# Rows of gates and of the final norm's weights, made beside other work and applied in the norm

**Trace summary.** One profiled execution on the slowest core, in us unless ns is written; L12 is line 12 of the kernel. 1 busy time (PEld: TensorE's weight loads), 2 busy tenths in 40 slices (PEclk: granted clock), 3 DMA queues, 4 the chain that ended last, 5 costly groups with the idle time before them and its releaser, 6 DMA issues. The chain is left out here.

```text
span 2477.8 us, 31681 instructions
## 1 busy us (share of the span) xinstructions
PE 2001.5 (81%) x13087; PEld 1097.3 (44%) x13087; DVE 649.1 (26%) x1770; ACT 437.6 (18%) x821; POOL 81.8 (3%) x87
## 2 busy tenths in 40 slices
PE   6978987877799999999399967777777475768874
PEld 4853654567333333333285743222222264645542
DVE  1271037933101010101436430000000246341112
ACT  2141014722010000000215220000000044111110
POOL 0000000000000000000100000000000000011111
PEclk9988989998799999999699979999999787879998
DMA  8401269943599999999620139999999822149996
GB/s 288 103 18 50 70 226 377 408 144 113 209 388 372 411 375 393 386 395 394 217 102 1 52 130 421 421 420 418 421 419 419 303 76 70 69 200 410 410 400 244
DMA packets 178345, 665.42 MB, mean 269 GB/s; under 512 B 19948, under 2 KB 63761, under 8 KB 141332
## 3 DMA queue, kind: packets, MB, share of 16 engines
q1 hardware_dynamic: 163128, 625.49, 64.8%
q0 software_dynamic: 10944, 23.09, 2.6%
q10 hardware_dynamic: 4124, 14.72, 1.5%
HBM read 653.78 MB, written 26.23 MB: 274 GB/s over the span
## 5 line engine op out<-in xcount | busy, mean ns | idle before, releaser
L2322 PE MATMUL PS<-ring,AREA 128*64 128x512 f32 x1792 | 415.5, 606 | 128.4 <-DMA ring<-moe_w_down_in 38.2
L2062 PE MATMUL PS<-ring,AREA 128*32 128x512 f32 x4608 | 507.9, 596 | 0.5 <-DMA ring<-moe_w_up_in 0.5
L132 PE MATMUL PS<-ring,AREA 128*128 128x256 f32 (+2 forms) x1496 | 326.9, 381 | 8.9 <-PEq L88 8.1
L132 PEld LDWEIGHTS PS<-ring,AREA 128*128 128x128 f32 x1496 | 282.7, 190 | 51.7 <-issue 12.8
L2322 PEld LDWEIGHTS PS<-ring,AREA 128*64 128x64 f32 x1792 | 142.8, 139 | 364.4 <-issue 346.5
L2062 PEld LDWEIGHTS PS<-ring,AREA 128*32 128x32 f32 x4608 | 144.2, 110 | 326.7 <-issue 319.8
L132 PE MATMUL PS<-AREA 128*64 128x128 f32 (+5 forms) x616 | 129.3, 374 | 25.1 <-PEq L88 22.1
L2335 PE MATMUL PS<-ring,AREA 128*64 128x256 f32 x1024 | 119.9, 387 | 22.5 <-DMA ring<-w_gate_in 13.3
L132 PE MATMUL PS<-AREA,ring 128*128 128x512 f32 (+1 forms) x336 | 115.8, 506 | 1.8 <-PEq L88 1.1
L557 PE MATMUL PS<-IDENT,AREA 128*128 128x128 f32 x248 | 42.8, 349 | 86.4 <-PEq L88 86.4
L2335 PEld LDWEIGHTS PS<-ring,AREA 128*64 128x64 f32 x1024 | 82.7, 139 | 50.5 <-issue 16.4
(11 more groups left out here) (364 smaller groups left out, 1631.2 us busy)
## 6 DMA issues: line engine op xcount, KB each, us to landing
ring<-moe_w_gate_in SPq DMA_DIRECT2D x128, 1024.0 KB, 8.6
ring<-moe_w_up_in SPq DMA_DIRECT2D x128, 1024.0 KB, 10.5
ring<-moe_w_down_in SPq DMA_DIRECT2D x128, 1024.0 KB, 8.7
ring<-ada_w_in SPq DMA_DIRECT2D x48, 1024.0 KB, 10.1
ring<-w_gate_in SPq DMA_DIRECT2D x32, 1024.0 KB, 10.0
ring<-w_up_in SPq DMA_DIRECT2D x32, 1024.0 KB, 10.4
ring<-w_down_in SPq DMA_DIRECT2D x32, 1024.0 KB, 10.3
ring<-w_ada_in SPq DMA_DIRECT2D x24, 1024.0 KB, 12.1
```

Source lines behind the costliest of these rows:

```text
L132: ins = pe.matmul(out, left, right, start=first and i == 0, stop=last and i == len(pairs) - 1, skip_group_check=True)
L2062: ins = pe.matmul(K.PS[32 * j:32 * j + 32, bank, :], left[:, k, b * P + 32 * j:b * P + 32 * j + 32], w[i // 2][:, i % 2, half * 512:half * ...
L2322: ins = pe.matmul(K.PS[i * C:i * C + C, first_bank + half, :], left[:, (2 * c + k) * P + i * C:(2 * c + k) * P + i * C + C], pair[i][:, k, ...
```

**Timings so far.**

| what | value |
|---|---|
| median of three runs | 2481.75 us (2473.71 to 2492.87) |
| the profiled execution | 2479.57 us, span 2477.8 us |
| TensorE busy | 2001.5 us (81%) |
| VectorE busy | 649.1 us (26%) |
| ScalarE busy | 437.6 us (18%) |
| 1267 to 1295 us, k, v projection | TensorE busy 27.86 of 28.00 us, clock 1.00, DMA share 0.22 |
| 1393 to 1408 us, around the first `spread` | clock 1.00 |
| 1440 to 1900 us, experts of layer 1 | DMA share 0.95, 393 GB/s |
| 2109 to 2113.4 us, recurrence's norm | TensorE busy 3.75 us, clock 0.50 |
| 2118.3 to 2123.2 us, the third `spread` | TensorE busy 3.75 us, clock 0.62 |
| 2123.2 to 2127 us, output projection | TensorE busy 3.72 us, clock 1.00 |

**Task.**

```python
def rms_norm(x, g):
    xf = x.astype(F32)
    y = xf * lax.rsqrt(jnp.mean(xf * xf, axis=-1, keepdims=True) + EPS)
    return (y * g.astype(F32)).astype(x.dtype)

# first_block, for each of two layers (256 latents x, 256 context tokens xc)
    h = rms_norm(x, norm_mix_g[layer]) * (1.0 + sc1) + sh1
    ...                                   # layer 1: windowed attention with q, k, v projections
    x = x + g1 * y                        # g1: one row of 1024, the same for all tokens
    h2 = rms_norm(x, norm_ffn_g[layer]) * (1.0 + sc2) + sh2
    f = routed_moe(...)                   # 16 experts, two for each token
    x = x + g2 * f
return rms_norm(x, final_norm_g)          # end of first_block
# the second block then has attention beside a linear recurrence, whose outputs
# are normed, projected, multiplied by its own g1, and 32 experts
```

**Modification.**

`spread` goes. `row_pieces` gives its three parts apart: the scaled identity blocks, the products with ones, and the copies. The gate of the windowed attention is made in the k, v projection (blocks on VectorE, products on TensorE ahead of the second chunk, copies on ScalarE) and kept in a place of its own; that projection uses six banks in place of eight. The gate of the second block is made in the recurrence's norm (blocks on VectorE ahead of its work, copies on ScalarE after its root). The final weight row is made in "outputs by token" (blocks and copies on ScalarE). The final norm scales and multiplies by the weight in one VectorE instruction for each tile, writing `X` in place, where VectorE and ScalarE had scaled one tile each and a phase after `spread` multiplied.

```diff
@@ -479,7 +479,7 @@
             settle_modulation(K, v, layer, bias, gains, sections)
 
 
-def normalise(K, tiles, width, source, scaled, groups=1, beside=None):
+def normalise(K, tiles, width, source, scaled, groups=1, beside=None, gain=None):
 
 
 
@@ -505,7 +505,10 @@
             v.wait_ge(root.sem, root.at(1))
             v.reciprocal(K.STAT[:, 0:n], K.STAT[:, 0:n]).then_inc(scales.sem, scales.up())
             v.wait_ge(scales.sem, scales.at(1))
-            if groups == 1:
+            if gain is not None:
+                for i, t in enumerate(tiles):
+                    v.scalar_tensor_tensor(scaled(t), source(t), K.STAT[:, i:i + 1], gain, ALU.mult, ALU.mult)
+            elif groups == 1:
                 for i, t in list(enumerate(tiles))[0::2]:
                     v.tensor_scalar(scaled(t), source(t), K.STAT[:, i:i + 1], None, ALU.mult)
             else:
@@ -529,7 +532,7 @@
 
             act.wait_ge(sums.sem, sums.at(1))
             act.activation(K.STAT[:, 0:n], K.STAT[:, 0:n], ACT.Sqrt).then_inc(root.sem, root.up())
-            if groups == 1:
+            if groups == 1 and gain is None:
 
                 act.wait_ge(scales.sem, scales.at(1))
                 for i, t in list(enumerate(tiles))[1::2]:
@@ -605,31 +608,6 @@
         return ins
 
     turn(K, tiles, KT, lambda t, k: K.YN[:, t, k * P:k * P + P], drain, feed=2 if normed else 0)
-
-
-def spread(K, source, out):
-
-    diag, own = K.counted("diagonals"), K.counted("bank_filled")
-    with K.phase("spread") as block:
...
 def spread_beside(K, section, streams, scratch, banks):
@@ -660,11 +638,35 @@
     return {"tensor": tensor, "scalar": scalar}
 
 
-def gated_residual(K, tiles, YT, section, spread_before=False):
-
-    streams = (0, 1) if len(tiles) == 4 else (0,)
-    for s in () if spread_before else streams:
-        spread(K, lambda k, s=s: K.MOD[:, 8 * section + k, s:s + 1], K.GB[:, s, :])
+def row_pieces(K, name, source, scratch, banks, out):
+
+
+    diag, done = K.counted(f"{name}_diagonals"), K.counted(f"{name}_rows")
+    scratch = scratch.rearrange("p a n -> p (a n)")
+
+    def diagonals(eng):
+        for k in range(KT):
+            scaled_copy(K, eng, scratch[:, k * P:k * P + P], K.IDENT[:, :], source(k)).then_inc(diag.sem, diag.up())
+
+    def sums(pe):
+        for k in range(KT):
+            pe.wait_ge(diag.sem, diag.at(k + 1))
+            ins = pe.matmul(K.PS[:, banks[k // 4], (k % 4) * P:(k % 4) * P + P], K.ONES[:, :],
+                            scratch[:, k * P:k * P + P], start=True, stop=True, skip_group_check=True)
+            if k % 4 == 3:
+                ins.then_inc(done.sem, done.up())
+
+    def copies(eng):
+        for b in range(2):
+            eng.wait_ge(done.sem, done.at(b + 1))
+            copy(K, eng, out[:, b * 512:b * 512 + 512], K.PS[:, banks[b], :])
+
+    return diagonals, sums, copies
+
+
+def gated_residual(K, tiles, YT, section, gates=None):
+
+    gates = K.GB if gates is None else gates
     own = K.counted("vector_step")
 
     def product(pe, w, bank, c, o):
@@ -677,7 +679,7 @@
         cols = slice(c * CHUNK_COLS, (c + 1) * CHUNK_COLS)
         half = (c * len(tiles) + o) % 2
         tmp = K.SQ[:, half * CHUNK_COLS:(half + 1) * CHUNK_COLS]
-        v.tensor_tensor(tmp, bank[:, 0:CHUNK_COLS], K.GB[:, s, cols], ALU.mult).then_inc(own.sem, own.up())
+        v.tensor_tensor(tmp, bank[:, 0:CHUNK_COLS], gates[:, s, cols], ALU.mult).then_inc(own.sem, own.up())
         v.wait_ge(own.sem, own.last())
         return v.tensor_tensor(K.X[:, t, cols], K.X[:, t, cols], tmp, ALU.add)
 
@@ -1351,11 +1353,15 @@
             engine=lambda c, o: "va"[o % 2])
     def turned_by_place(v):
         axial(K, v, LAT, lambda t: row(2 * t), 16)
-        wait_drained(K, v, LAT, 8)
+        wait_drained(K, v, LAT, 6)
         axial(K, v, LAT, lambda t: K.LF[:, t, :], 8)
 
+    diagonals, sums, copies = row_pieces(K, "gate", lambda k: K.MOD[:, 16 + k, 0:1], K.AREA[:, 42:44, :], (6, 7),
+                                         K.ODD_GATES[:, 0, :])
     project(K, "k, v", 2, 4, lambda pe, w, bank, c, o: product(pe, w, bank, o), drain_kv,
-            engine=lambda c, o: "a", beside=({"at": 2, "vector": turned_by_place},))
+            engine=lambda c, o: "a", banks=6,
+            beside=({"at": 0, "vector": diagonals}, {"at": 1, "tensor": sums, "scalar": copies},
+                    {"at": 2, "vector": turned_by_place}))
     turn(K, LAT, 8, lambda t, k: row(2 * t)[:, k * P:k * P + P],
          lambda eng, bank, k: copy(K, eng, QT[:, k, 0:256], bank[:, 0:256]))
     turn(K, (0, 1, 2, 3), 4, lambda t, g: K.LF[:, t, g * P:g * P + P],
@@ -1741,15 +1747,19 @@
 
     sums, root = K.counted("square_sums"), K.counted("roots")
     R = K.SQ[:, 0:256]
-    with K.phase("recurrence's norm") as block:
+    diagonals, gate_sums, copies = row_pieces(K, "gate", lambda k: K.MOD[:, 16 + k, 0:1], K.AREA[:, 20:22, :], (1, 2),
+                                              K.GB[:, 0, :])
+    with K.phase("recurrence's norm and the gate's rows") as block:
         @block.tensor
         def _(pe):
 
             ins = products(pe, K.PS[:, 0, 0:256], [(K.ONES[:, :], H_[:, j, :]) for j in range(4)])
             ins.then_inc(sums.sem, sums.up())
+            gate_sums(pe)
 
         @block.vector
         def _(v):
+            diagonals(v)
             v.wait_ge(sums.sem, sums.at(1))
             v.tensor_scalar(R, K.PS[:, 0, 0:256], 1.0 / 512, EPS, ALU.mult, ALU.add).then_inc(root.sem, root.up())
             v.wait_ge(root.sem, root.at(2))
@@ -1763,6 +1773,7 @@
         def _(act):
             act.wait_ge(root.sem, root.at(1))
             act.activation(R, R, ACT.Sqrt).then_inc(root.sem, root.up())
+            copies(act)
 
 
 def ranks_below(K, v, own, s, n, groups, out):
@@ -2618,7 +2629,7 @@
     else:
         quad_experts(K, NT, E, F, C, rows, H2, ACC)
     dmas = E * C // P
-    outputs_by_token(K, NT, rows, dmas, 1 + len(clear))
+    outputs_by_token(K, NT, rows, dmas, 1 + len(clear), label == 1)
     overflow(K, HT, tiles, E, F, weights, rows, label)
     K.arrived["rows_written"] += 16 * NT
     if NT == 4:
@@ -2635,12 +2646,20 @@
     return tuple(rows(a, 8).rearrange("p (t a) n -> p t (a n)", a=2) for a in (0, 24))
 
 
-def outputs_by_token(K, NT, rows, dmas, zeros):
+def outputs_by_token(K, NT, rows, dmas, zeros, final_gain):
 
     first, second = by_token(rows)
     streams = 2 if NT == 4 else 1
     diag, own = K.counted("diagonals"), K.counted("bank_filled")
+    diagonals, sums, copies = row_pieces(K, "gain", lambda k: K.col("final", 1, k), rows(20, 2), (4, 5),
+                                         K.GB[:, 1, :])
     with K.phase("outputs by token; gates") as block:
+        if final_gain:
+            @block.scalar
+            def _(act):
+                diagonals(act)
+                copies(act)
+
         @block.gpsimd
         def _(g):
             if NT == 4:
@@ -2677,6 +2696,8 @@
                                     tmp[s][:, k * P:k * P + P], start=True, stop=True, skip_group_check=True)
                     if k % 4 == 3:
                         ins.then_inc(own.sem, own.up())
+            if final_gain:
+                sums(pe)
 
 
 def overflow(K, HT, tiles, E, F, weights, rows, label):
@@ -2868,6 +2889,7 @@
         K.ST = take(52, 6).rearrange("p (d i) n -> p d i n", d=2)
         K.OUTB = take(12, 4)
         K.GB = take(16, 4).rearrange("p (s a) n -> p s (a n)", s=2)
+        K.ODD_GATES = take(40, 2).rearrange("p (s a) n -> p s (a n)", s=1)
         K.IDENT, K.ONES, K.STRICT = (K.sb(n, [P, P]) for n in ("IDENT", "ONES", "STRICT"))
         K.MASKS = K.sb("MASKS", [P, 1 + len(LEVELS), P], U8)
         K.MASKS32 = take(52, 4).rearrange("p a n -> p (a n)")[:, 0:(1 + len(LEVELS)) * P].rearrange(
@@ -2985,7 +3007,7 @@
             yield "diff"
             hgrn2(K, HT, YT)
             yield "hgrn"
-            gated_residual(K, all_tiles, YT, 2, spread_before=True)
+            gated_residual(K, all_tiles, YT, 2)
             modulated(K, 1, all_tiles, HT)
             yield "mix0"
             K.beside_experts = lambda v: settle_modulation(K, v, 1, "ada_b1", ("mix1", "ffn1"))
@@ -2995,18 +3017,13 @@
             modulated(K, 0, all_tiles, HT)
             window_attention(K, HT, YT)
             yield "swa"
-            gated_residual(K, LAT, YT, 2)
+            gated_residual(K, LAT, YT, 2, gates=K.ODD_GATES)
             modulated(K, 1, LAT, HT)
             yield "mix1"
             K.beside_experts = lambda v: settle_modulation(K, v, 2, "ada_b2", ("norm1", "norm2"))
             experts(K, HT, LAT, 16, 1024, CAP[1], (0, 16), route_first, [G(n, 1) for n in first_moe], 1)
-            normalise(K, LAT, D, lambda t: K.X[:, t:t + 1, :], lambda t: K.YN[:, t:t + 1, :])
-            spread(K, lambda k: K.col("final", 1, k), K.GB[:, 0, :])
-            with K.phase("final norm's gain") as block:
-                @block.vector
-                def _(v):
```

(4 more changed lines are left out.)

**Effect.** Change in run time: -0.67%.

The changed kernel takes 2465.97 us (median of 13 runs, 2461.85 to 2472.41) where the kernel before takes 2481.75 us (13 runs, 2473.71 to 2494.92). The ratio is 0.9933 with a 95% interval of 0.9915 to 0.9951. That is 16.6 us less (0.0067 x 2481.75), with an interval of 12.2 to 21.1 us.

The account below looks back on a forecast made before the run. Where the change acts, it held no engine or transfer full; each `spread` stands alone on the path. 3.5 - 2.0 + 6.5 + 5.2 - 2.0 = 11.2 us less gives 2470.5 us, range 2460 to 2481 us.

Parts of the forecast that it names:

- within 1%: Whole kernel: a time within 1% of the kernel before, given 95%; faster by over 1% had 3%, slower 2%.
- The final norm: From the scaling to the next norm: two VectorE instructions of 1.28 us and a 0.35 us boundary remain, 6.5 us go.
- The second block's gate: Between the recurrence's norm and the second block's output projection: only `spread` stands on the path, so 5.2 us go.
- The step that failed: Second block's output projection: starting sooner, some first products may run at TensorE's half clock, which costs 2 us.
- The first gate: Windowed attention's gate: 3.5 us go before the output projection; sums on full TensorE in the k, v projection return 2.05 us.
- Time saved ahead of the experts: Experts run at the weight queue's rate but start once the projection frees slots, so time saved earlier should reach the end.
- Six banks for eight: In the k, v projection: part of the strongest opposing case, where costs take back all gains and layout adds 5 us, 2487 us.

**Why the prediction came out right, and where it missed.**

The main cause of the gain: three stretches of work that stood alone on the path between two phases were taken off it. In each of them VectorE, TensorE and VectorE again had worked in turn, while the other engines and the weight queue stood still (DMA share 0.01, 0.00 and 0.01). With the profiles' own lengths the three come to 3.0 + 6.6 + 5.2 = 14.8 us, inside the measured 12.2 to 21.1 us. The change with the two gates alone measured 7.2 us less than the kernel before (2.2 to 12.2 us), and with the final norm alone 7.7 us less (2.5 to 12.9 us); together 14.9 us beside 16.6 us. These intervals leave room for an interplay of some microseconds, and what makes up the last 1.8 us isn't shown.

- **The total.** Forecast were 11.2 us less, 2470.5 us, within 2460 to 2481. Measured were 2465.97 us, 16.6 us less by the ratio. The time lies in the range, the direction and "within 1%" hold, and the centre was too cautious by 4.5 us. Both misses below, 2.0 us for the clock and 1.3 to 1.8 us at the first gate, go that way.
- **The final norm: 6.5 us forecast, 6.60 us measured.** From the scaling to the next norm it went from 9.42 to 2.82 us, and in all four kernels with the changed norm it is 2.82 us. One fused instruction for each tile cost 1.24 us, against 0.75 and 1.15 us side by side on two engines; that loses 1.3 us in the norm and saves the product of 2.36 us, the `spread` and two phase boundaries. The weight row was done at 1963.56 us, 2.0 us before the first gather was issued. The Trainium skill's page "VectorE: DVE Perf Modes", in "Rules for kernel authors", says to minimise the number of operations in a chain on this engine, rather than to fuse for speed; the trace agrees on the number of operations: for each tile one instruction of 1.24 us took the place of a scaling (0.75 us on VectorE) and a product (1.18 us).
- **The second block's gate: 5.2 us forecast, 5.19 us measured** from the norm's start to the projection's, 13.72 to 8.53 us; it was 14.06 us with the final norm alone changed, and 8.83 us with the two gates alone changed, so the gain lies between 4.9 and 5.5 us. The blocks ran under the norm's own matmuls and the copies under VectorE's last instructions.
- **The step that failed: 2 us for a later rise of the clock.** The forecast let the clock rise when it had risen before (at 2123 us, it said; the profile shows 2122.0), so that a projection that starts sooner would meet half clock. The clock rose sooner too. In the kernel before, and with the final norm alone changed, TensorE was idle for 5.1 us between the norm's products and the gate's sums, and the clock rose 12.4 and 12.7 us after the norm's first product. With the sums right behind the norm's products it rose 4.3 to 5.9 us after it in all four kernels, always ahead of the projection, and it was full as the projection began. The profile of the changed kernel had another dip instead: the clock fell 0.7 us into the projection, and its first tile took 5.41 us in place of 3.73. The three other kernels with the same gate in the norm didn't have it (3.73 us each). Two of them had longer idle gaps ahead of the projection, but their clock had risen 1.5 us sooner; the third had six more products in the gap. What decides it is not shown; as a cost that every run pays, the term was wrong. The Trainium skill's page "TensorE: Matmul & The Clock Gate", in "What's actually happening", says that the gate's activity window is free-running and does not start anew with the kernel; two kernels with the same code in the norm, in which the clock rose 4.3 and 5.8 us after the same product, agree with that.
- **The first gate: 3.5 - 2.0 = 1.5 us forecast, 2.8 to 3.3 us measured.** Both terms were sized about right: the lone phase cost 3.49 us, and the sums on the full TensorE cost 1.79 us. What was missed is a third term. With the sums in the k, v projection the attention behind it ran for less time at half clock, and came out 1.1 to 1.6 us shorter, in three profiles of three (97.68 to 97.72 us against 98.83, 98.83 and 99.29 us). TensorE's busy time in it fell from 95.50 to 94.38 us, and the mean granted clock over its first 25 us was 0.80 in one profile with the separate phase and 0.86 in one without. Whether the added activity caused that or the shifted start was not tried.
- **Time saved ahead of the experts reaches their end**, as forecast, though the DMA share is 0.95 in them: from the windowed attention's output projection to the final norm the kernels with the separate gate phase took 583.23 to 586.04 us, and those without 583.70 to 586.31 us.
- **Six banks for eight** cost nothing that shows: in the profile with the two gates alone the second run of matmuls in the projection lasted 13.98 us beside 14.05 us of the first, and none waited for a bank.

Left open: the change with the first gate alone undone measured 0.9948 of the time before, beside 0.9933, which would put that gate's share at 3.7 us. But the intervals overlap, and the whole change with six idle products added measured 0.9949, so the times don't show the first gate's share; that it is about 3 us rests on the traces alone.

**What to carry to other kernels.**

A small helper phase costs its whole length, 3.5 to 5.2 us here, if all engines meet before and after it, however little work it holds; split it into its parts by engine and put each part under a phase whose end is set by another engine. Where one part lands on the engine that is full (here 1.79 us on TensorE), it comes back in full, so a place under a wait for a transfer is better than one beside a dense projection. Judge such a change by the stretch around it in several profiles and not by two spans, which here differed by 9.2 us while the timed runs differed by 16.6 us.

**What the runs showed of the hardware that was not expected.**

- The same sixteen passes of a `spread` on TensorE took 2.05 us at full clock and 3.75 us at half clock, and 2.21 to 3.07 us where the clock rose under way. The two lone phases ahead of which TensorE had been idle for 5.1 and 19.8 us paid the half clock too (3.75 and 3.78 us).
- TensorE's clock stayed at full speed through idle gaps of 3.0 and 2.65 us, and fell 0.7 us after the end of one of 1.9 us. A single profile can't tell a cost of a change from this.
- Closing an idle gap of 5.1 us between two groups of small matmuls let the clock rise 4.3 to 5.9 us after the first of them, where it had risen after 12.4 and 12.7 us.
- The path ahead of the change, the same code in six profiles, ended between 1263.57 and 1272.54 us: a spread of 9 us, as large as either half of the gain.
